# Hybrid mLSTM block: start of the last backward sweep, gate join, and feed-forward run-ahead

## What was changed

Forward results of the last two tiles (30 and 31) of each head stay on chip: ScalarE writes them into the buffers from which the next sweep's first two steps read. The gate weights of head 3 get a second buffer, in a place where projection weights lay, and are loaded one block before the sweep begins. In the last sweep the backward numerators alternate between banks 4 and 5, and the gates are joined by two operations on VectorE, with the factor of a quarter put into the weight vector `mhs` beforehand. For the first feed-forward group the ring `fT` has 16 places instead of 4, eight first products stand ahead of its first second product in the order of the program, the weights are loaded in another order, and weights whose place overlaps the larger ring are loaded after its sixteenth entry.

```diff
-        wog = alloc([128, 8, 512], BF16, ["wog"])
-        wog_sem = new_dsem()
+        wogs = [alloc([128, 8, 512], BF16, ["wog"])]
...
+        def RW(h):
+            return R("wog2") if h == 3 else R("wog")
...
         def load_og(h):
-            DMA("sp", wog, wg_d[h], [R("wg_d", h, j, m) for j in range(2) for m in range(4)], [R("wog")], wog_sem)
+            if h == 3:
+                wogs.append(alloc([128, 8, 512], BF16, ["wog2"], at=base_b))
+            DMA("sp", wogs[h // 3], wg_d[h], [R("wg_d", h, j, m) for j in range(2) for m in range(4)], [RW(h)], wog_sem[h // 3])
             DMA("sp", mhs[h % 2], mhgb[:, h * 256:(h + 1) * 256], [], [R("mhs", h % 2)], mhs_sem[h % 2])
+            if h == 3:
+                TS("pool", mhs[1], mhs[1], 0.25, 1.0, ALU.mult, ALU.mult, [R("mhs", 1)], [R("mhs", 1)])
...
+        def BNB(h, i):
+            return (4, 5)[i % 2] if h == 3 else 5
...
-            nb = BN[dirn]
+            nb = BNB(h, i) if dirn == "B" else BN["F"]
...
-                DMA("sp", hfi[k3], hf_d[hB % 2][bsl, :], [RHF(hB, iB)], [R("hfi", k3)], hfi_sem[k3])
+                if iB < 30:
+                    DMA("sp", hfi[k3], hf_d[hB % 2][bsl, :], [RHF(hB, iB)], [R("hfi", k3)], hfi_sem[k3])
...
-                TS("dve" if hF is None else "pool", tg[k2], tg[k2], 0.5, 0.5, ALU.mult, ALU.add, [RT], [RT])
-                TT("pool", y2[k2], tg[k2][:, 0:256], tg[k2][:, 256:512], ALU.mult, [RT], [R("y2", k2)])
-                TT("pool", y2[k2], y2[k2], mhs[hB % 2], ALU.mult, [R("y2", k2), R("mhs", hB % 2)], [R("y2", k2)])
+                if hF is None:
+                    STT(y2[k2], tg[k2][:, 0:256], 1.0, mhs[hB % 2], ALU.add, ALU.mult, [RT, R("mhs", hB % 2)], [R("y2", k2)])
+                    STT(y2[k2], tg[k2][:, 256:512], 1.0, y2[k2], ALU.add, ALU.mult, [RT, R("y2", k2)], [R("y2", k2)])
+                else:
+                    TS("pool", tg[k2], tg[k2], 0.5, 0.5, ALU.mult, ALU.add, [RT], [RT])
+                    TT("pool", y2[k2], tg[k2][:, 0:256], tg[k2][:, 256:512], ALU.mult, [RT], [R("y2", k2)])
+                    TT("pool", y2[k2], y2[k2], mhs[hB % 2], ALU.mult, [R("y2", k2), R("mhs", hB % 2)], [R("y2", k2)])
...
                 fsl = slice(iF * 128, (iF + 1) * 128)
-                ACTF(hfo[k2], banks[BN["F"]][:, 0:256], AF.Copy, [PB(BN["F"]), RSM], [R("hfo", k2)], scale=sml[:, so + 2:so + 3])
-                DMA("sp", hf_d[hF % 2][fsl, :], hfo[k2], [R("hfo", k2)], [RHF(hF, iF)], hfo_sem[k2])
+                if iF >= 30:
+                    turn_f.append((hF, iF, so, RSM))
+                else:
+                    ACTF(hfo[k2], banks[BN["F"]][:, 0:256], AF.Copy, [PB(BN["F"]), RSM], [R("hfo", k2)], scale=sml[:, so + 2:so + 3])
+                    DMA("sp", hf_d[hF % 2][fsl, :], hfo[k2], [R("hfo", k2)], [RHF(hF, iF)], hfo_sem[k2])
...
-                STT(hs[k2], banks[BN["B"]][:, 0:256], sml[:, so + 3:so + 4], hfi[k3], ALU.mult, ALU.add,
-                    [PB(BN["B"]), RSM, R("hfi", k3)], [R("hs", k2)])
+                bn = 5 if hF is not None else BNB(hB, iB)
+                STT(hs[k2], banks[bn][:, 0:256], sml[:, so + 3:so + 4], hfi[k3], ALU.mult, ALU.add,
+                    [PB(bn), RSM, R("hfi", k3)], [R("hs", k2)])
...
+            while turn_f:
+                hF_, iF_, so_, RSM_ = turn_f.pop()
+                kd = (32 * (hF_ + 1) + 31 - iF_) % 3
+                ACTF(hfi[kd], banks[BN["F"]][:, 0:256], AF.Copy, [PB(BN["F"]), RSM_], [R("hfi", kd)], scale=sml[:, so_ + 2:so_ + 3])
...
-            if 1 < hF:
+            if 1 < hF < 4:
...
+                if nxt == 31:
+                    load_og(3)
...
+        def late_load(key, fn):
+            if set(prange[key]) & set(fTu):
+                late.append((key, fn))
+            else:
+                fn()
...
         fT = [place([128, 256], BF16, [("fT", k)]) for k in range(4)]
+        place_w1(1, 1)
+        FD = 16
+        fTx = place([128, FD - 4, 256], BF16, [("fT", k) for k in range(4, FD)])
+        fTu = placed[-1]
+        place_w1(2, 1)
+        place_w1(3, 1)
...
+        for u in fTu:
+            when[u] = 50
...
+        def fring(g, ft):
+            return ft if g == order_g[0] and ft < FD else ft % 4
...
-            bk = (0, 1, 3)[c3] if fctr[0] >= 4 else fctr[0] % 2
+            bk = (0, 1, 3)[c3] if fctr[0] >= FD else fctr[0] % 2
             fctr[0] += 1
-            b4 = ft % 4
+            b4 = fring(g, ft)
...
+        for kind, c in [(1, 0), (1, 1), (1, 2), (1, 3), (2, 0), (2, 1), (2, 2), (1, 4), (2, 3), (1, 5), (2, 4), (1, 6), (2, 5), (1, 7), (2, 6), (2, 7)]:
+            (load_w1 if kind == 1 else load_w2)(c)
...
-        ffn1(g0, 0)
-        ffn1(g0, 1)
+        LA = 8
+        for ft in range(LA):
+            ffn1(g0, ft)
         for n, g in enumerate(order_g):
             nx = order_g[n + 1] if n + 1 < NG else None
             steps = p4_steps(nx) if nx is not None else {}
             for ft in range(32):
-                if ft + 2 < 32:
+                if n == 0 and ft + 2 < LA:
+                    pass
+                elif ft + 2 < 32:
                     ffn1(g, ft + 2)
...
+                if n == 0 and ft == FD - 1:
+                    for key, fn in late:
+                        SCH.alias([("fT", k) for k in range(4, FD)], [key])
+                        fn()
```

More of the change, by code:

```diff
@@ L880, in build_program @@
         sml = alloc([128, NSM * 8], F32, [(nm, m) for nm in ("sml", "sq") for m in range(NSM)])
-        wog = alloc([128, 8, 512], BF16, ["wog"])
-        wog_sem = new_dsem()
+        wogs = [alloc([128, 8, 512], BF16, ["wog"])]
+        wog_sem = [new_dsem() for _ in range(2)]
         for s_ in range(1, NS):
@@ L1057, in chunk_pair @@
                 k3 = t % 3
-                DMA("sp", hfi[k3], hf_d[hB % 2][bsl, :], [RHF(hB, iB)], [R("hfi", k3)], hfi_sem[k3])
+                if iB < 30:
+                    DMA("sp", hfi[k3], hf_d[hB % 2][bsl, :], [RHF(hB, iB)], [R("hfi", k3)], hfi_sem[k3])
                 recur("B", hB, iB)
-                MMG([(banks[BOG][:, 0:512], hTt(kc, iB), wog[:, kc, :], kc == 0, kc == 7) for kc in range(8)],
-                    [RH(iB), R("wog")], [PB(BOG)])
+                MMG([(banks[BOG][:, 0:512], hTt(kc, iB), wogs[hB // 3][:, kc, :], kc == 0, kc == 7) for kc in range(8)],
+                    [RH(iB), RW(hB)], [PB(BOG)])
                 RT = R("tg", k2)
                 ACTF(tg[k2], banks[BOG][:, 0:512], AF.Tanh, [PB(BOG)], [RT], scale=0.5)
-                TS("dve" if hF is None else "pool", tg[k2], tg[k2], 0.5, 0.5, ALU.mult, ALU.add, [RT], [RT])
-                TT("pool", y2[k2], tg[k2][:, 0:256], tg[k2][:, 256:512], ALU.mult, [RT], [R("y2", k2)])
-                TT("pool", y2[k2], y2[k2], mhs[hB % 2], ALU.mult, [R("y2", k2), R("mhs", hB % 2)], [R("y2", k2)])
+                if hF is None:
[5 more added lines that the diff above has]
+                    TT("pool", y2[k2], y2[k2], mhs[hB % 2], ALU.mult, [R("y2", k2), R("mhs", hB % 2)], [R("y2", k2)])
             iB = None if hB is None else iB
@@ L1071, in chunk_pair @@
             if aF is None:
-                den, wvn, n_ = banks[BN["B"]][:, 256:257], wvi[:, aB:aB + 1], 1
-                rb = [PB(BN["B"])]
+                den, wvn, n_ = banks[BNB(hB, iB)][:, 256:257], wvi[:, aB:aB + 1], 1
+                rb = [PB(BNB(hB, iB))]
                 dn, rd = sml[:, so + 1:so + 2], sml[:, so + 3:so + 4]
@@ L1100, in chunk_pair @@
                 DMA("sp", mixa_d[bsl, hB * 256:(hB + 1) * 256], mxo[k2], [R("mxo", k2)], [R("mixa_d", iB, hB)], mxo_sem[k2])
+            while turn_f:
+                hF_, iF_, so_, RSM_ = turn_f.pop()
+                kd = (32 * (hF_ + 1) + 31 - iF_) % 3
+                ACTF(hfi[kd], banks[BN["F"]][:, 0:256], AF.Copy, [PB(BN["F"]), RSM_], [R("hfi", kd)], scale=sml[:, so_ + 2:so_ + 3])
+        turn_f = []
         casts = []
@@ L1143, in build_program @@
         now = {("wqkv", p_) for p_ in range(3)} | {("kT", k, j) for k in range(2) for j in range(2)} | {("acc", k) for k in range(3)}
+        now |= {("wog",)}
         now |= {("v", "F", k, j) for k in range(2) for j in range(2)} | {("P", "F", k) for k in range(2)}
@@ L1148, in build_program @@
         freed(now, 0)
+        freed({("wog2",)}, 9)
         for k in range(8):
@@ L1154, in build_program @@
             when[u] = 99
+        placed, prange, late = [], {}, []
+        def late_load(key, fn):
[3 more added lines that the diff above has]
+                fn()
         def place(shape, dt, res):
@@ L1168, in place @@
                 when[u] = 99
+            placed.append(range(best[1], best[1] + nu))
+            prange[res[0]] = placed[-1]
             return alloc(shape, dt, res, at=best[1] * 32)
@@ L1204, in build_program @@
         for c in range(1, 6):
-            place_w1(c, 1)
+            if c > 3:
+                place_w1(c, 1)
             place_w2(c, 1)
         place_w1(6, 1)
+        for u in fTu:
+            when[u] = 50
         g2s = place([128, D], F32, ["g2s"])
```

(22 more changed lines are left out.)

## The program it belongs to

```python
h = modulate(rmsnorm(x, norm1_g), sh1, sc1)
z = h @ w_in
qk, v_a, o_a, u_b, v_b, mg_pre, if_pre = split(z)
hA = mlstm_bidirectional(qh, kh, vh, gates)   # fwd + flip(bwd): 4 heads of 256
hA = hA * rsqrt(mean(hA * hA, axis=-1) + EPS) * mh_g
y_a = hA * sigmoid(o_a)
y_b = spatial_gating(gelu(u_b), gelu(v_b), ...)
gate_a, gate_b = split(sigmoid(mg_pre))
x = x + g1 * ((gate_a * y_a + gate_b * y_b) @ w_out)
h2 = modulate(rmsnorm(x, norm2_g), sh2, sc2)
x = x + g2 * (square(relu(h2 @ w1)) @ w2)     # 1024 -> 4096 -> 1024
return rmsnorm(x, normf_g)
```

## Baseline

| what | value |
|---|---|
| median of 3 runs | 2346.45 us (2344.16 to 2347.35) |
| profiled execution | 2342.24 us, span 2340.7 us |
| busy in the span: TensorE | 2211.5 us (94%) |
| VectorE, ScalarE, GpSimd | 1414.3, 1134.6, 923.3 us |
| chain that ended last: TensorE, VectorE, issue, DMA | 76%, 8%, 6%, 4% |

### Profiler output for the unedited kernel

One profiled execution on the slowest core, in us unless ns is written; L12 is line 12 of the kernel. 1 busy time (PEld: TensorE's weight loads), 2 busy tenths in 40 slices (PEclk: granted clock), 3 DMA queues, 4 the chain that ended last, 5 costly groups with the idle time before them and its releaser, 6 DMA issues.

```text
span 2340.7 us, 49311 instructions; the slowest of 8 cores (2332.2 to 2340.7 us)
## 1 busy us (share of the span) xinstructions
PE 2211.5 (94%) x15044; PEld 1337.3 (57%) x15044; DVE 1414.3 (60%) x3077; ACT 1134.6 (48%) x2291; POOL 923.3 (39%) x1153
## 2 busy tenths in 40 slices
PE   5999999999999999999868999999999999999997
PEld 1454545555666555555524566666666666666664
DVE  2768887788888778888758533343333343434433
ACT  4645554488766566666635333333333333333332
POOL 1656666111576566666656412222112222221220
PEclk7999999999999999999989999999999999999998
DMA  9544444224334544544565511110111111111100
GB/s 306 176 120 138 131 122 127 77 51 100 82 76 102 117 97 104 144 100 98 146 184 184 178 55 55 55 32 33 55 55 55 47 55 55 55 55 55 41 7 35
DMA packets 109265, 219.96 MB, mean 94 GB/s; under 512 B 15687, under 2 KB 65415, under 8 KB 102158
## 3 DMA queue, kind: packets, MB, share of 16 engines
q1 hardware_dynamic: 105006, 187.16, 25.3%
q0 software_dynamic: 4000, 29.66, 8.2%
HBM read 196.08 MB, written 79.71 MB: 118 GB/s over the span
## 4 chain that ended last, share of the span: by engine, by line
PE 76%; DVE 8%; issue 6%; DMA 4%; POOL 3%; ACT 2%; SPq 1%; DVEq 0%; POOLq 0%; ACTq 0%
PE ps L361 74%; DVE arena L401 5%; POOL arena L396 2%; PE ps L373 2%; ACT arena L381 1%; DMA arena<-x 1%; DVE arena L396 1%; DMA arena<-w_ada 1%; DMA arena<-wg_d 1%; SPq L354 1%; DMA mixa_d<-arena 1%; DVE arena L656 0%; DMA arena<-wsT 0%; POOL arena L393 0%; DVEq L1411 0%
## 5 line engine op out<-in xcount | busy, mean ns | idle before, releaser
L361 PE MATMUL ps<-arena 128*128 128x256 bf16 (+6 forms) x14020 | 2168.1, 321 | 95.6 <-DVE arena L401 34.7
L361 PEld LDWEIGHTS ps<-arena 128*128 128x128 bf16 (+1 forms) x14020 | 1276.4, 98 | 946.8 <-issue 183.9
L396 POOL TENSOR_TENSOR arena<-arena 128x1 f32<-128x1 f32 (+3 forms) x647 | 694.4, 1081 | 1056.4 <-ACT arena L381 353.9
L401 DVE SCALAR_TENSOR_TENSOR arena<-ps,arena 128x256 bf16<-128x256 f32 (+6 forms) x1474 | 606.4, 414 | 615.7 <-ACT arena L381 480.0
L381 ACT ACTIVATE arena<-ps 128x256 f32<-128x256 f32 (+2 forms) x974 | 495.2, 522 | 837.7 <-PE ps L361 702.0
L381 ACT ACTIVATE arena<-arena 128x256 bf16<-128x256 f32 (+6 forms) x566 | 405.4, 725 | 244.6 <-DVE arena L401 92.5
L381 ACT ACTIVATE arena<-ps,arena 128x512 f32<-128x512 f32 (+3 forms) x512 | 252.3, 519 | 106.6 <-DVE arena L396 31.3
L401 DVE SCALAR_TENSOR_TENSOR arena<-arena 128x256 bf16<-128x256 f32 (+4 forms) x259 | 277.9, 1074 | 30.9 <-POOL arena L396 17.9
L396 DVE TENSOR_TENSOR arena<-ps,arena 128x512 bf16<-128x512 f32 (+4 forms) x298 | 170.8, 580 | 106.1 <-PE ps L361 102.1
L393 POOL TENSOR_SCALAR arena<-arena 128x1 f32<-128x1 f32 (+2 forms) x317 | 152.8, 483 | 143.5 <-ACT arena L381 107.3
L401 DVE SCALAR_TENSOR_TENSOR arena<-arena,ps 128x514 f32<-128x514 f32 x240 | 178.7, 745 | 27.7 <-PE ps L361 24.8
(11 more groups left out here) (17 smaller groups left out, 90.3 us busy)
## 6 DMA issues: line engine op xcount, KB each, us to landing
arena<-x SPq DMA_DIRECT2D x64, 512.0 KB, 4.9
arena<-w_ada SPq DMA_DIRECT2D x8, 2048.0 KB, 11.5
hf_d<-arena SPq DMA_DIRECT2D x128, 128.0 KB, 3.4
arena<-hf_d SPq DMA_DIRECT2D x128, 128.0 KB, 2.9
w_d<-w POOLq DMA_DIRECT2D x32, 512.0 KB, 6.4
out<-arena SPq DMA_DIRECT2D x30, 512.0 KB, 3.5
arena<-w_d SPq DMA_DIRECT2D x13, 1024.0 KB, 5.6
arena<-w_vum SPq DMA_DIRECT2D x12, 1024.0 KB, 16.8
```

The costliest lines, as they stand in the source:

```text
L361: ins = e.matmul(o_, l_, r_, start=st, stop=sp)
L396: return E(eng, lambda e, o_=o_, a_=a_, b_=b_, op=op: e.tensor_tensor(o_, a_, b_, op), reads, writes, 0.6 if op == ALU.pow else vcost(eng, ...
L401: e.scalar_tensor_tensor(o_, a_, sc, b_, op0, op1), reads, writes, vcost("dve", o_))
```

## Timing with the edit

Faster: a run takes 0.57% less time than it did.

The kernel after took 2332.85 us (median of 6 executions). Its ratio to the kernel before is 0.9943, 95% interval 0.9929 to 0.9958: about 13 us faster. 2325 us had been predicted, with 2310 to 2342 us as the range. Medians here can contain executions in which one die ran slower; the ratios leave these out, and without them the kernel after took 2330.0 to 2334.3 us.

The account below looks back on a forecast made before the run. After about 1320 us TensorE runs almost without a gap, so only the last sweep could give time back. Gains from transfers, join and run-ahead sum to about 21 us, giving 2325 us, range 2310 to 2342 us.

Parts of the forecast that it names:

- Transfers at the turn: Start of last sweep: second gate buffer and results on chip remove most of 22 us waits; 12 to 15 us gained.
- Join: Later in last sweep: two 256-column VectorE operations replace one of 512 and two GpSimd ones; 0 to 4 us gained.
- Run-ahead: Last sweep: sixteen squared activations ahead instead of four move twelve groups of eight matmuls into TensorE's gaps; 5 to 8 us.
- The way to the other side: Last sweep: two new join operations keep 727 ns each, adding 25 us on VectorE; 2356 us; chance of slower 0.07.

## Afterwards

### Why the prediction was right in direction and too large

The time fell by 13 us where 21 us had been forecast, inside the range. That it lies there is luck: the sum was not right in its terms. In the trace most of the main gain came from outside the waits that had been counted, and two parts that had been counted as gains cost time.

**Main cause.** Keeping the forward results of the last two tiles of each head on chip, alone, took the kernel to 2322.96 us, ratio 0.9904, which is 22.5 us. That is the whole gain and more. Of the rest, the new join alone on top of it took back about 11 us (ratio 0.9950), and the second gate buffer with the alternating banks about 14 us (0.9965); with all three on top of it nothing measurable was left (0.9985). The run-ahead then brought about 10 us, to 0.9943. Without join, buffer and banks it brought nothing that the intervals resolve (0.9897 against 0.9904).

**Transfers at the turn, 12 to 15 us forecast.** The step that failed was to take the waits on the chain as removable time. The gate weights' 13.79 us and the results' 5.90 and 2.48 us did leave the chain. But from step 24 of 32 of the fourth sweep to step 4 of the last (read from the one reciprocal in each step, median of the eight cores) the kernel took 61.8 us, against 63.6 us: 1.8 us won. The 13.79 us are the time of the load from issue to landing, and it was not independent of the other transfers: with the results on chip alone, the gate weights still in their one buffer, it took 8.0 us instead of 13.2 us on the median of the cores. So the second buffer had less to take away. And a 64 KB store of a product, with two buffers, came up with 13.67 us: steps 28 to 30 of the fourth sweep took 19.9 us, where they had taken 10.4 us. The Trainium skill's "DMA: Bandwidth & Descriptors", under queues, rings and completion order, says that descriptors on one ring are taken in order; the trace fits in so far as stores of this size landed in 9.2 us on the median beside loads of 0.5 and 1 MB and in 5.4 us when four of these were held back, but it does not tell the order from a sharing of the DMA engines. What the stall costs stays open. Four buffers for the stored products took the two steps to 13.0 us and the kernel to 2336.78 us (ratio 0.9960), but with them no squared activation (what a first product leaves for the second) was done before the sweep's last step, where 12 had been. Holding the four loads back took the two steps to 13.0 us and the kernel to 2335.03 us (ratio 0.9953), but a store took 14.22 us behind the turn instead.

**What wasn't in the sum.** The results stay on chip at every turn, not only at the last. Before the last turn begins all kernels with this part are 5.6 to 7.1 us ahead, in nine traces of nine. The prediction looked only at the last sweep. The lead is not won at the earlier turns, which got no shorter (18.0 and 15.4 us before, 18.9 and 20.1 us after, from the last step of a sweep to the second of the next), but between them.

**Join, 0 to 4 us gain forecast.** The sizes were right: two operations of 421 ns for one of 681 ns, and the multiplication by both gates beside them from 727 to 481 ns, so that VectorE's load stayed (17.12 us of 20 against 17.66). The Trainium skill's "SBUF — State Buffer", under who interferes with whom, says that a VectorE operation with two inputs in SBUF contends with a GpSimd operation that reads SBUF; the trace agrees: in the kernel before, from 1200 to 1320 us on the eight cores, the multiplication by both gates took 751 ns on the mean where a GpSimd instruction ran beside it (224 times) and 484 ns where none did (17 times). That VectorE was the fullest engine held for the one stretch that was read; over these 120 us it was busy 98.8 us and TensorE 98.9 us. The step that failed was from load to path: from an equal load on VectorE and a shorter way through GpSimd a gain was concluded. With the join as the only addition to the results on chip, the matmuls of the recurrence waited 17.9 us for VectorE instead of 8.7 us, and TensorE lost 8.3 us more (49.5 against 41.2 us, counting its idle time and the busy time multiplied by one minus the granted clock, from 1130 to 1400 us). The join now stands in VectorE's queue with the recurrence, which would explain these waits; that it is the place in the queue was not shown apart. The way through the tanh, whose buffer the join reads, does not explain them: in that kernel the tanh waited 6.3 us for VectorE where it had waited 8.0 us for GpSimd. Undoing the join in the full kernel gave nothing that can be seen (2330.5 and 2331.8 us, against 2330.0 to 2334.3 us); that the run-ahead fills most of those gaps there fits this, but was not shown apart.

**Run-ahead, 5 to 8 us gain forecast.** Taken out of the full kernel, it was worth about 10 us (ratio 0.9985 without it, 0.9943 with it), and the stretch behind the last step of the last sweep was 1023.7 us without and 1013.3 us with it. The mechanism was right. Its count was not: twelve groups of eight matmuls were to move, and eight did (12 squared activations done before the sweep's last step, where 4 had been), about 8 us by the row of 120 such matmuls, busy 14.9 us, in the kernel after from 1200 to 1320 us. The gain in time depends on what the other parts leave, since on top of the results on chip alone it was not resolved.

**The way to the other side, 2356 us.** It needed the two new operations of the join to take 727 ns each; they took 421 ns. The join did cost time, about 11 us, but not by VectorE's load.

**What stays open.** Which wait makes the buffer and the banks cost 14 us: the two were not tried apart. With them, too, the matmuls of the recurrence waited longer for VectorE (14.3 us instead of 8.7 us), so that both costs show in the same wait. The scheduler orders all engines anew for every edit, so a run shows what an edit does to this program, and part of it may be the new order. That holds for the gain of the results on chip as well: of its 16.5 us in the trace 5.6 us come before step 24 of the fourth sweep, 1.8 us from there to step 4 of the last, and 9.1 us behind that (about 8 of them up to step 24 of the last sweep), and TensorE lost 4.1 us less to its lower clock (10.7 to 6.6 us). That the edit brings them is shown; by which wait, is not.

### What to carry to other kernels

When TensorE is full behind a stage, the worth of a change in that stage is the TensorE time that it stops losing there, not the waits that leave the chain and not an earlier end of the stage: with four product buffers the sweep ended 27 us earlier than in the full change and the kernel took no less time, since the first products that had stood in the sweep now came behind it. A change of several parts should be timed part by part, since here one part gave 22.5 us and two others took most of it back. Moving work to the engine that drives a recurrence can cost even when that engine's busy time stays equal, here about 11 us.

### What the runs showed of the hardware that was not expected

A 64 KB store took up to 12.9 us from issue to landing at the turn, with a median of 4.9 us (kernel after, core 0, 1140 to 1200 us):

```profile
DMA to landing us min/median/max: 1.8/4.9/12.9
```

The granted clock was 0.74 from 1160 to 1180 us in the kernel after, a mean between its levels of 1.2 and 2.4 GHz; TensorE was busy 8.99 of these 20 us. From 1260 us on, with TensorE at 17.28 us or more of 20, it was 1.00, the higher level. Busy time multiplied by one minus the granted clock, from 1130 to 1400 us, was 10.7 us before, 6.6 us after, and 4.9 us with results on chip and run-ahead alone.
